# The first tile of a weight unit takes the pass with the weight's rest as a second sweep, in the state-space units and the ffn up-projections

## The chip, the cores and the metric

The kernel runs on one core of a Trainium2 chip. The metric is the device time of one execution in microseconds (us), lower is better; several executions give a median. A profile is one further execution with the hardware profiler on.

## What is computed

Two blocks of two layers each on 512 tokens of width 1024, all in float32. The first block puts 16 learned tokens ahead of the 512 (528 in all), and runs a state-space mixer, a feed-forward part (ffn), attention and a second ffn. The second block has two attention layers of other kinds. The change touches the mixer of the first layer and the up-projections of both ffn parts:

```
z, xbc, dt_raw = split(u @ w_in, ...)                # mixer: z, x, B, C from one projection
xbc = silu(causal_dwconv(xbc, conv_w, conv_b))
...                                                  # chunked scan over heads, gate, norm
return hg @ w_out                                    # mixer: output projection (called s below)

h = causal_dwconv(u @ w_up, conv_w, conv_b)          # ffn
g, val = split(h, 2)
return (silu(g) * val) @ w_down
```

## The kernel before

**Three products for one.** TensorE (PE) multiplies values rounded to a shorter float format, and each operand is carried as a rounded high part and a rest. A product is the sum of three: high weight by high input, high weight by the input's other part, rest of the weight by high input. The helper `three` issues them one after another, for each of the k slices of 128 rows and for each half of the columns:

```
mm(out_, r32(ah), r32(bh), start=start, stop=False)      # L720: high weight, high input
mm(out_, r32(ah), r32(b), start=False, stop=False)       # L721: high weight, other input
return mm(out_, r32(a), r32(bh), start=False, stop=stop) # L722: weight's rest, high input
```

**Units of weight.** Weights come in units of 128 x 2048 values through a ring. SyncE (SP) loads a unit. ScalarE (ACT) makes its high part (L1410, semaphore `high_full`). GpSimd (POOL) subtracts that from the raw unit and so makes the rest, in four instructions (L2490 and, inside the mixer, L2499; semaphore `rest_full`). There are two slots each for raw, high and rest. ACT starts on unit h + 2 when PE has closed the last tile of unit h. A unit serves two output tiles of 8 k slices (z, x, the B and C pair, the ffn up-projections), or four tiles of 4 k slices (s). An output tile is a PSUM tile (PS, PD) that VectorE (DVE) or ACT reads.

**Order of the work.** In the mixer all engines walk one list of steps (`ssd_order`), PE in `pe_step`; projections of the next group of heads and output tiles of the last one (steps s, j = 0 to 7, 4 to a unit) stand between the steps of the scan. The step C closes the B and C pair's unit; the steps s with j = 4 and j = 5 come right behind it, and then a step `spread` (L875), which waits for ACT's `carry` (L1507). DVE runs the convolutions (L1924, L1930, L1933) in the same list's order. The ffn stages go through `project_units`: units 0 to 2 of the first half take the raw input, with the argument `ready` for unit 0; units 3 to 10 take a normalised input, with `ready` for unit 3, whose k slices wait one by one for POOL (L2508).

**Where PE waits.** `unit_ready` makes PE wait for `rest_full` ahead of every unit, in the mixer ahead of every tile. `acquire` and `ssd_acquire` wait for a free PSUM tile.

Of the kernel before, what the change touches and what calls it, by code (L numbers as in the profile page):

```python
# [19 lines left out]
P = 128  # L20
# [204 lines left out]
def build(nc, x_in, stream, down, params_in, tables_in, out):  # L225
    ctx = ExitStack()
    with ctx:
# [463 lines left out]
        def _(pe):  # L691
# [26 lines left out]
            def three(out_, a, ah, b, bh, start, stop):  # L718

                mm(out_, r32(ah), r32(bh), start=start, stop=False)  # L720
                mm(out_, r32(ah), r32(b), start=False, stop=False)  # L721
                return mm(out_, r32(a), r32(bh), start=False, stop=stop)  # L722

            def project(stage, it, per, j, r, k_n, mcol, moving, high=None, ready=None, within=None, tile=None, of_k=None):

                if tile is None:
                    tile = ssd_tile(j) if stage == "ssd" else tile_of(stage, j)
                width = moving.shape[2]
                v0 = first_column(width)
                cut = lambda w: w[:, 0:k_n * (DK * P if k_n == DK else SLOT) // k_n].rearrange("p (k m) -> p k m", k=k_n)  # L730
                w = cut(rest_slot(H0[stage] + r) if high is not None else ring[:, slot_of(stage, r), :])
                for k in of_k or range(k_n):
                    if within and k == k_n - 1:
                        within()
                    if ready:
                        pe.wait_ge(ready[0], (ready[1][k] if isinstance(ready[1], list) else ready[1] + k) + 1)
                    for a, b in pieces(width):
                        out_, first, last_ = tile[:, v0 + a:v0 + b], k == 0, k == k_n - 1
                        if high is None:
                            last = mm(out_, w[:, k, mcol:mcol + P], moving[:, k, a:b], start=first, stop=last_)  # L740
                        else:
                            wh = cut(high_slot(H0[stage] + r))
                            last = three(out_, w[:, k, mcol:mcol + P], wh[:, k, mcol:mcol + P], moving[:, k, a:b],
                                         high[:, k, a:b], first, last_)
                return last

            def unit_ready(stage, it, r):
                if stage in RUN_OF:
                    done, value = rest_done(H0[stage] + r)
                    pe.wait_ge(done, it * R + value)  # L750
                else:
                    pe.wait_ge(w_ready[slot_of(stage, r)], 16 * it + 16 * (nth_plain(stage, r) // R + 1))

            def project_units(stage, units, moving, high=None, ready=None, within=None):

                first = units[0] if isinstance(units, range) else 0
                for r in units if isinstance(units, range) else range(units):
                    unit_ready(stage, 0, r)
                    for m in range(2):
                        acquire(pe, stage, 0, 2 * R, 2 * r + m)  # L760
                        new = r == first and m == 0
                        project(stage, 0, 2 * R, 2 * r + m, r, KD, m * P, moving, high, ready if new else None,
                                within if new else None).then_inc(ps_full, 1)

            HALVES = [(0, LH), (LH, L)]
            Bs, Btok, S_ = ssd["Bs"], ssd["Btok"], ssd["S"]
# [14 lines left out]
            def pe_step(what, g, j):  # L781
# [20 lines left out]

                elif what in ("B", "C", "x", "z"):
                    unit = SSD_UNIT[what, g, j]
                    unit_ready("ssd", 0, unit)
                    ssd_acquire(M)
                    mcol = P if what == "C" else P * (j % 2)
                    first = (sem("u0_full"), 0) if (what, g) == ("B", 0) else None
                    project("ssd", 0, 1, M, unit, KD, mcol, uT, uh, first).then_inc(ps_full, 1)

                elif what == "s":
                    unit = SSD_UNIT[what, g, j]
                    unit_ready("ssd", 0, unit)
                    ahead = 3 if g == GROUPS - 1 else 0

                    def channels(n, of_k=None):
                        return project("ssd", 0, 1, M + n, unit, 4, P * ((j + n) % 4), x_of(g), y_high(g),
                                       (sem("yn_full"), 4 * g) if j == n == 0 else None, of_k=of_k)

                    if j >= ahead:  # L820
                        ssd_acquire(M)
# [103 lines left out]
            def ffn_pe(i):  # L925
                n = ffn_width(i)
                for half, part in enumerate("ab"):
                    if half == 0:
                        project_units(f"ffn{i}{part}", range(FIRST), uT[:, :, 0:n], uh[:, :, 0:n],
                                      (u_full, U_BASE[f"ffn{i}"]), lambda: stats(f"ffn{i}", n))  # L930
                        project_units(f"ffn{i}{part}", range(FIRST, DK), ul2[:, :, 0:n], uh2[:, :, 0:n],
                                      (sem("n_full"), 8 * i))
                    else:
                        project_units(f"ffn{i}{part}", DK, ul2[:, :, 0:n], uh2[:, :, 0:n])
                    stage = f"down{i}{part}"
                    acts_ready = (sem("act_full"), DK * (2 * i + half))

                    def body(it, count):
                        for r in range(count):
                            unit_ready(stage, it, r)  # L940
                            acquire(pe, stage, it, R, r)
                            project(stage, it, R, r, r, DK, 0, *(ffn[x][:, :, META - SKIP if i else 0:n] for x in ("act", "acth")),
                                    acts_ready if r == 0 else None).then_inc(ps_full, 1)
                    body(0, 8)
# [3 lines left out]
            def tokens_major(stage, n_units, moving, high, tokens):  # L948

                for r in range(n_units):  # L950
                    unit_ready(stage, 0, r)
# [273 lines left out]
            pe.wait_ge(sem("pe_in"), 1)  # L1225
            for which, stage in enumerate(("ck", "cv")):
                for hid in range(2):
                    unit_ready(stage, 0, hid)
# [95 lines left out]
                if u == 4:  # L1324
                    last.then_inc(sem("no_full"), 1)

            unit_ready("od_z", 0, 3)
            late_gate(0)
            for n in range(2):
                acquire(pe, "oout", 0, 2, n)  # L1330
# [1462 lines left out]
```

## Time and profile before

| | us |
|---|---|
| median of 3 runs | 2307.72 |
| lowest, highest | 2302.77, 2310.04 |
| the profiled execution's own time | 2307.89 |
| its span, first to last instruction | 2306.1 |

The mean granted TensorE clock of the profiled execution is 0.991 of full speed. Between span and time lie 1.8 us of start and end. In the rows a name such as `PE PS L720` is engine, tile written and line. `PEld` is PE's loading of weights, which runs beside its matmuls. `DVEq`, `ACTq`, `SPq` are sequencers. "issue" is time in which the engine waited for nothing that the profile shows. Matmuls overlap in the rows: one is shown as 0.28 us long while the next starts 0.12 us later.

### The profile page before, as it was taken

What the parts mean: (1) busy time and instruction counts of PE and PEld (TensorE: products, weight loads), DVE (VectorE), ACT (ScalarE), POOL (GpSimd) and SP (SyncE); (2) the same over time, 40 slices, a digit from 0 to 9 for tenths busy, and PEclk for the clock granted to TensorE, in tenths of its full rate; (3) what the DMA queues carried; (4) which work ended last, traced back from release to release, by engine and by line L of the source; (5) the groups of instructions that cost most, each with busy time, mean ns of one, the idle gap of its engine ahead of it and who ended that gap; (6) DMA issues with size and microseconds to landing.
All of it is one profiled execution on the core that took longest, in us unless ns stands there. A gap on an engine that the chain in (4) does not pass through costs nothing.

```text
span 2306.1 us, 38488 instructions
## 1 busy us (share of the span) xinstructions
PE 2212.1 (96%) x15924; PEld 1935.8 (84%) x15924; DVE 1240.1 (54%) x1874; ACT 905.4 (39%) x1447; POOL 1006.1 (44%) x924
## 2 busy tenths in 40 slices
PE   8999999889999999999998999999999999999997
PEld 7898988889999999985698989987786577886666
DVE  6776777868527734344369716743214641115763
ACT  4564645533223233346433312333113532126762
POOL 4445444565555540032246555544344234334751
PEclk9999999999999999999999999999999999999999
DMA  4211122122222222220022222222222012350000
GB/s 164 77 72 66 64 74 74 37 74 92 76 99 92 75 100 97 87 74 1 1 92 74 75 102 102 85 77 92 92 92 100 28 56 90 99 179 38 24 15 37
DMA packets 29372, 175.59 MB, mean 76 GB/s; under 512 B 3984, under 2 KB 4496, under 8 KB 12304
## 3 DMA queue, kind: packets, MB, share of 16 engines
q1 hardware_dynamic: 29200, 173.14, 21.3%
q8 instruction: 126, 2.06, 0.4%
q14 instruction: 46, 0.38, 0.0%
HBM read 166.71 MB, written 2.10 MB: 73 GB/s over the span
## 4 chain that ended last, share of the span: by engine, by line
PE 77%; DVE 9%; issue 4%; ACT 3%; POOL 3%; DVEq 2%; SPq 1%; DMA 0%; ACTq 0%; POOLq 0%
PE PS L720 19%; PE PS L721 19%; PE PS L722 19%; POOL ring_r L2490 2%; DVE arena L1933 2%; PE PS L1029 2%; PE PS L1273 2%; PE PC L1293 2%; PE PD L1319 2%; PE PD L720 1%; PE PD L721 1%; PE PD L722 1%; DVE arena L2151 1%; PE PD L1059 1%; DVEq L408 1%
## 5 line engine op out<-in xcount | busy, mean ns | idle before, releaser
L722 PE MATMUL PS<-arena_r,ring_r 128*128 128x264 f32 (+2 forms) x3520 | 1076.9, 306 | 0.0
L2490 POOL TENSOR_TENSOR ring_r<-ring,arena_r 128x512 fp32r<-128x512 f32 (+1 forms) x456 | 596.4, 1338 | 803.6 <-ACT arena_r L1410 803.6
L722 PEld LDWEIGHTS PS<-arena_r,ring_r 128*128 128x128 f32 x3520 | 667.5, 190 | 30.1
L720 PE MATMUL PS<-arena_r,arena_r 128*128 128x264 f32 (+2 forms) x2160 | 654.1, 303 | 17.0 <-POOL arena_r L2508 6.2
L721 PE MATMUL PS<-arena_r,arena_r 128*128 128x264 f32 (+2 forms) x2160 | 647.6, 300 | 0.0
L720 PE MATMUL PS<-arena_r 128*128 128x264 f32 (+3 forms) x1552 | 488.1, 315 | 11.7 <-POOL ring_r L2490 5.1
L1410 ACT ACTIVATE arena_r<-ring 128x2048 fp32r<-128x2048 f32 (+1 forms) x144 | 258.5, 1795 | 499.8 <-PE PS L722 452.6
L720 PEld LDWEIGHTS PS<-arena_r,arena_r 128*128 128x128 f32 x2160 | 409.1, 189 | 41.2 <-issue 9.8
L721 PE MATMUL PS<-uT_r,arena_r 128*128 128x264 f32 (+2 forms) x1360 | 429.9, 316 | 0.0
L721 PEld LDWEIGHTS PS<-arena_r,arena_r 128*128 128x128 f32 x2160 | 409.7, 190 | 13.2 <-issue 0.5
L720 PEld LDWEIGHTS PS<-arena_r 128*128 128x128 f32 x1552 | 295.0, 190 | 33.5 <-POOL ring_r L2490 6.0
L721 PEld LDWEIGHTS PS<-uT_r,arena_r 128*128 128x128 f32 x1360 | 259.2, 191 | 16.8 <-issue 0.5
L2499 POOL TENSOR_TENSOR ring_r<-ring,arena_r 128x512 fp32r<-128x512 f32 x128 | 181.7, 1446 | 160.3 <-ACT arena_r L1410 159.5
L2091 DVE TENSOR_TENSOR hT<-hT,PS 128x512 f32<-128x512 f32 (+2 forms) x56 | 38.8, 693 | 239.7 <-PE PS L722 239.4
L2151 DVE SCALAR_TENSOR_TENSOR arena<-arena,par 128x528 f32<-128x528 f32 (+1 forms) x176 | 158.9, 903 | 13.1
L1539 ACT ACTIVATE arena<-PS 128x528 f32<-128x528 f32 (+1 forms) x76 | 46.0, 605 | 252.3 <-PE PS L722 252.0
L1839 DVE TENSOR_TENSOR arena<-PS,sd 128x512 f32<-128x512 f32 (+1 forms) x46 | 32.0, 697 | 171.6 <-PE PS L722 171.1
L2148 DVE TENSOR_SCALAR arena<-arena,par 128x528 f32<-128x528 f32 (+1 forms) x88 | 79.1, 899 | 67.6 <-ACTq L408 63.6
L2650 POOL TENSOR_SCALAR arena<-arena 128x128 f32<-128x128 f32 (+3 forms) x128 | 78.7, 627 | 68.4 <-DVE arena L2440 68.1
L722 PE MATMUL PD<-arena_r,ring_r 128*128 128x264 f32 (+1 forms) x336 | 97.3, 289 | 0.0
L1933 DVE SCALAR_TENSOR_TENSOR arena<-arena,par 128x528 f32<-128x528 f32 x72 | 79.3, 1101 | 5.9 <-issue 0.5
L1737 ACT ACTIVATE arena<-arena 128x128 f32<-128x128 f32 (+3 forms) x128 | 71.1, 556 | 27.5 <-DVEq L408 22.8
(389 smaller groups left out, 3038.9 us busy)
## 6 DMA issues: line engine op xcount, KB each, us to landing
ring<-stream SPq DMA_DIRECT2D x130, 1024.0 KB, 4.8
ring<-down SPq DMA_DIRECT2D x32, 704.0 KB, 4.0
hT<-x_in SPq DMA_DIRECT2D x4, 528.0 KB, 7.6
arena<-tables SPq DMA_DIRECT2D x4, 512.0 KB, 3.8
arena<-arena SPq DMA_DIRECT2D x16, 128.0 KB, 2.4
out<-uT SPq DMA_DIRECT2D x4, 512.0 KB, 2.8
par<-params SPq DMA_DIRECT2D x1, 1634.5 KB, 14.1
arena<-arena SPq DMA_DIRECT2D x8, 136.0 KB, 3.5
```

The costliest lines, as they stand in the source:

```text
L720: mm(out_, r32(ah), r32(bh), start=start, stop=False)
L721: mm(out_, r32(ah), r32(b), start=False, stop=False)
L722: return mm(out_, r32(a), r32(bh), start=False, stop=stop)
L1029: return mm(sb_z(u, e)[:, a:a + rhs.shape[1]], w, rhs, start=False, stop=True, skip_group_check=True)
L1410: A(r32(high_slot(h)[:, 0:width]), raw_slot(h)[:, 0:width], ACT.Copy).then_inc(sem("high_full"), 1)
L1737: A(x, x, ACT.Exp, bias=od["nm"][:, n % 4, i:i + 1], scale=-1.0, accum_out=od["rs"][:, n % 4, i:i + 1])
L1933: last = V.scalar_tensor_tensor(cv, raw[:, k:k + L], w(k), cv, ALU.mult, ALU.add)
L2148: V.tensor_scalar(out_, ffn[raw][:, 0:width], w(0), b, ALU.mult, ALU.add)
L2151: last = V.scalar_tensor_tensor(out_, ffn[raw][:, k:k + width], w(k), out_, ALU.mult, ALU.add)
L2490: last = G.tensor_tensor(r32(low[:, cut]), raw[:, cut], split(high[:, cut]), ALU.subtract)
L2499: last = G.tensor_tensor(r32(low[:, cut]), raw[:, cut], split(high[:, cut]), ALU.subtract)
L2650: last = G.tensor_scalar(x, x, od["rs"][:, n % 4, i:i + 1], od["gates"][:, 6 * t + 3 * e + 1 + b, a:a + 1], ALU.mult, ALU.mult)
```

## The change

In a tile that "opens" its unit, PE waits for the unit's high part alone, runs the two products with the high weight over all k slices, then waits for the rest and runs the third product over all k slices in a second sweep into the same PSUM tile. It does so for B of groups 1 to 3, every first x and z tile of a unit, s with j = 4, and the first tile of every ffn up-projection unit other than one that gets `ready`. The other tiles keep the order of three; tiles that don't open a unit lose their wait for the rest, except in the stages outside the mixer and the up-projections, which keep `rest_ready` ahead of a unit. The down-projections, attention projections and the second block are not changed.

```diff
+                wh = cut(high_slot(H0[stage] + r)) if high is not None else None
                 for k in of_k or range(k_n):
...
                     for a, b in pieces(width):
                         out_, first, last_ = tile[:, v0 + a:v0 + b], k == 0, k == k_n - 1
+                        x = moving[:, k, a:b]
                         if high is None:
...
+                        elif opens:
+                            mm(out_, r32(wh[:, k, mcol:mcol + P]), r32(high[:, k, a:b]), start=first, stop=False)
+                            mm(out_, r32(wh[:, k, mcol:mcol + P]), r32(x), start=False, stop=False)
                         else:
...
+                if opens:
+                    if within:
+                        within()
+                    rest_ready(stage, it, r)
+                    for k in range(k_n):
+                        for a, b in pieces(width):
+                            last = mm(tile[:, v0 + a:v0 + b], r32(w[:, k, mcol:mcol + P]), r32(high[:, k, a:b]), start=False,
+                                      stop=k == k_n - 1)
                 return last
...
+            def rest_ready(stage, it, r):
+                done, value = rest_done(H0[stage] + r)
+                pe.wait_ge(done, it * R + value)
+
+            def high_ready(stage, it, r):
+                pe.wait_ge(sem("high_full"), it * R + H0[stage] + r + 1)
...
                 for r in units if isinstance(units, range) else range(units):
-                    unit_ready(stage, 0, r)
+                    sweeps = stage.startswith("ffn") and not (ready and r == first)
+                    (high_ready if sweeps else rest_ready)(stage, 0, r)
...
                     unit = SSD_UNIT[what, g, j]
-                    unit_ready("ssd", 0, unit)
+                    opens = what == "B" and g > 0 or what in ("x", "z") and j % 2 == 0
+                    if (what, g) == ("B", 0):
+                        rest_ready("ssd", 0, unit)
+                    elif opens:
+                        high_ready("ssd", 0, unit)
...
-                    unit_ready("ssd", 0, unit)
                     ahead = 3 if g == GROUPS - 1 else 0
+                    opens = j % 4 == 0
+                    if opens:
+                        (high_ready if j else rest_ready)("ssd", 0, unit)
```

How it moves instructions, at two places of PE's order. Only PE's order changes; the other engines issue what they issued, in the same order. In the rows, arena_r_52 is the high weight, ring_r_49 the weight's rest, arena_r_51, uT_r_50 and arena_r_53 the inputs; what stands in brackets is what the row waits for.

PE in the mixer, group 0's output tile s with j = 4, right behind step C, before:

```order
L722 MATMUL PS<-arena_r_52,ring_r_49 128x264
L720 MATMUL PS<-arena_r_51,arena_r_52 128x264 [waits ssd_free1,rest_full]
L721 MATMUL PS<-arena_r_51,arena_r_52 128x264
L722 MATMUL PS<-arena_r_51,ring_r_49 128x264
L720 MATMUL PS<-arena_r_51,arena_r_52 128x264
```

and with the change:

```order
L722 MATMUL PS<-arena_r_52,ring_r_49 128x264
L744 MATMUL PS<-arena_r_51,arena_r_52 128x264 [waits ssd_free1,high_full]
L745 MATMUL PS<-arena_r_51,arena_r_52 128x264
L744 MATMUL PS<-arena_r_51,arena_r_52 128x264
...
L754 MATMUL PS<-arena_r_51,ring_r_49 128x264 [waits rest_full]
L754 MATMUL PS<-arena_r_51,ring_r_49 128x264 x7
L720 MATMUL PD<-arena_r_51,arena_r_52 128x264 [waits ssd_free2]
```

The wait for `rest_full` has moved behind the tile's 16 products with the high weight, and the tile behind it (into PD) waits for its PSUM tile alone.

PE in the first ffn, from the second sweep of unit 2's first tile to the start of unit 3, with the change:

```order
L754 MATMUL PS<-arena_r_52,ring_r_49 128x264 [waits rest_full]
L754 MATMUL PS<-arena_r_52,ring_r_49 128x264 x15
L720 MATMUL PS<-arena_r_52 128x264 [waits ps_free1]
L721 MATMUL PS<-uT_r_50,arena_r_52 128x264
...
L720 MATMUL PS<-arena_r_53,arena_r_52 128x264 [waits n_full,ps_free0,rest_full]
L721 MATMUL PS<-arena_r_53,arena_r_52 128x264
```

Unit 3 still waits for its rest ahead of its first matmul, as it did.

## Rows read from the trace of the kernel before

**Rows 1.** The page: span, PE's busy time, and the chain's shares by engine

```profile
span 2306.1 us, 38488 instructions
PE 2212.1 (96%) x15924; PEld 1935.8 (84%) x15924; DVE 1240.1 (54%) x1874; ACT 905.4 (39%) x1447; POOL 1006.1 (44%) x924
PE 77%; DVE 9%; issue 4%; ACT 3%; POOL 3%; DVEq 2%; SPq 1%; DMA 0%; ACTq 0%; POOLq 0%
```

**Rows 2.** PE's waits for weight rests, whole span: us in total, times, longest

```profile
PE PS L720 <- POOL ring_r L2490: 8.4, 4, 3.3
PE PS L720 <- POOL ring_r L2499: 6.7, 4, 3.3
```

**Rows 3.** Timeline, PE: start, us, instruction, count, idle before it and its releaser

```profile
57.39 0.39 PE L720 MATMUL PS<-arena_r 128*128 128x264 f32 x1 [0.92 <-POOL ring_r L2499]
64.35 0.38 PE L843 MATMUL PD<-arena,par 16*128 16x32 f32 x2 [0.85 <-issue]
203.94 0.39 PE L720 MATMUL PS<-arena_r,arena_r 128*128 128x264 f32 x1 [1.27 <-POOL ring_r L2499]
211.19 0.47 PE L875 MATMUL PC<-acs_parts,pick 96*128 96x512 f32 x1 [1.14 <-ACT arena L1507]
311.60 0.39 PE L720 MATMUL PS<-arena_r,arena_r 128*128 128x264 f32 x1 [1.25 <-POOL ring_r L2499]
318.83 0.47 PE L875 MATMUL PC<-acs_parts,pick 96*128 96x512 f32 x1 [1.14 <-ACT arena L1507]
```

**Rows 4.** Timeline, PE: the other long waits for a rest, and unit 4's start

```profile
465.20 0.56 PE L720 MATMUL PS<-arena_r 128*128 128x264 f32 x1 [3.30 <-POOL ring_r L2499]
508.19 0.36 PE L720 MATMUL PS<-arena_r,arena_r 128*128 128x264 f32 x1 [1.75 <-POOL ring_r L2490]
526.60 0.36 PE L720 MATMUL PS<-arena_r,arena_r 128*128 128x264 f32 x1 [1.49 <-ACTq L410]
1221.05 0.39 PE L720 MATMUL PS<-arena_r,arena_r 128*128 128x258 f32 x1 [1.47 <-POOL ring_r L2490]
1575.47 0.50 PE L720 MATMUL PS<-arena_r 128*128 128x512 f32 x1 [1.86 <-POOL ring_r L2490]
```

**Rows 5.** Timeline, DVE, ahead of PE's starts at 64.35 and 211.19

```profile
60.30 3.33 DVE L1933 SCALAR_TENSOR_TENSOR arena<-arena,par 128x528 f32<-128x528 f32 x3
63.95 0.27 DVE L1967 COPY arena<-PS 128x128 f32<-128x128 f32 x1
202.71 0.71 DVE L1924 TENSOR_TENSOR arena<-PS,sd 128x528 f32<-128x528 f32 x1 [4.32 <-PE PS L722]
```

**Rows 6.** The chain in order of time, 202.5 to 226.3: start, us, what

```profile
209.16 1.28 ACT L1507
210.45 0.61 ACT arena L1507
211.19 0.47 PE PC L875
226.17 0.71 DVE arena L1924
```

**Rows 7.** Timeline, POOL: the rest of the unit that s with j = 4 opens

```profile
198.89 5.00 POOL L2499 TENSOR_TENSOR ring_r<-ring,arena_r 128x512 fp32r<-128x512 f32 x4 [17.41 <-ACT arena_r L1410]
```

**Rows 8.** Stretches: us, busy (instructions) of PE, PEld, DVE, ACT, POOL, clock, DMA

```profile
1576.70:1580.10 3.40, 3.40 (x9) 2.65 (x8) 1.09 (x2) 3.40 (x4) 0.97 (x1) 0.50 0.75 294
466.00:470.40 4.40, 4.40 (x21) 4.40 (x21) 2.28 (x4) 1.59 (x2) 3.75 (x3) 0.50 0.56 225
560.00:860.00 300.00, 300.00 (x2470) 300.00 (x2469) 159.34 (x169) 87.42 (x96) 151.03 (x120) 1.00 0.27 92
1245.00:1320.00 75.00, 75.00 (x623) 75.00 (x622) 59.33 (x63) 23.01 (x26) 39.12 (x26) 1.00 0.25 86
```

**Rows 9.** Timeline, PE in the last layer, and the stretch behind it

```profile
2099.93 0.52 PE L1293 MATMUL PC<-par,arena 128*128 128x128 f32 x3 [2.41 <-issue]
2099.93:2103.34 3.41, 3.41 (x35) 2.69 (x36) 2.70 (x10) 2.16 (x5) 1.27 (x2) 1.00 0.00 0
```

More of the change, by code:

```diff
@@ L722, in three, with project @@
                 return mm(out_, r32(a), r32(bh), start=False, stop=stop)
-            def project(stage, it, per, j, r, k_n, mcol, moving, high=None, ready=None, within=None, tile=None, of_k=None):
+            def project(stage, it, per, j, r, k_n, mcol, moving, high=None, ready=None, within=None, tile=None, of_k=None, opens=False):
                 if tile is None:
@@ L731, in project @@
                 w = cut(rest_slot(H0[stage] + r) if high is not None else ring[:, slot_of(stage, r), :])
+                wh = cut(high_slot(H0[stage] + r)) if high is not None else None
                 for k in of_k or range(k_n):
-                    if within and k == k_n - 1:
+                    if within and not opens and k == k_n - 1:
                         within()
@@ L738, in project @@
                         out_, first, last_ = tile[:, v0 + a:v0 + b], k == 0, k == k_n - 1
+                        x = moving[:, k, a:b]
                         if high is None:
-                            last = mm(out_, w[:, k, mcol:mcol + P], moving[:, k, a:b], start=first, stop=last_)
-                        else:
-                            wh = cut(high_slot(H0[stage] + r))
-                            last = three(out_, w[:, k, mcol:mcol + P], wh[:, k, mcol:mcol + P], moving[:, k, a:b],
-                                         high[:, k, a:b], first, last_)
-                return last
[L747 to L752, printed above, removed]
+                            last = mm(out_, w[:, k, mcol:mcol + P], x, start=first, stop=last_)
+                        elif opens:
+                            mm(out_, r32(wh[:, k, mcol:mcol + P]), r32(high[:, k, a:b]), start=first, stop=False)
+                            mm(out_, r32(wh[:, k, mcol:mcol + P]), r32(x), start=False, stop=False)
+                        else:
+                            last = three(out_, w[:, k, mcol:mcol + P], wh[:, k, mcol:mcol + P], x, high[:, k, a:b], first, last_)
+                if opens:
[6 more added lines that the diff above has]
+                                      stop=k == k_n - 1)
+                return last
+            def rest_ready(stage, it, r):
[3 more added lines that the diff above has]
+                pe.wait_ge(sem("high_full"), it * R + H0[stage] + r + 1)
             def project_units(stage, units, moving, high=None, ready=None, within=None):
@@ L762, in project_units @@
                         project(stage, 0, 2 * R, 2 * r + m, r, KD, m * P, moving, high, ready if new else None,
-                                within if new else None).then_inc(ps_full, 1)
+                                within if new else None, opens=sweeps and m == 0).then_inc(ps_full, 1)
             HALVES = [(0, LH), (LH, L)]
@@ L808, in pe_step @@
                     first = (sem("u0_full"), 0) if (what, g) == ("B", 0) else None
-                    project("ssd", 0, 1, M, unit, KD, mcol, uT, uh, first).then_inc(ps_full, 1)
+                    project("ssd", 0, 1, M, unit, KD, mcol, uT, uh, first, opens=opens).then_inc(ps_full, 1)
                 elif what == "s":
                     unit = SSD_UNIT[what, g, j]
-                    unit_ready("ssd", 0, unit)
                     ahead = 3 if g == GROUPS - 1 else 0
+                    opens = j % 4 == 0
+                    if opens:
+                        (high_ready if j else rest_ready)("ssd", 0, unit)
                     def channels(n, of_k=None):
                         return project("ssd", 0, 1, M + n, unit, 4, P * ((j + n) % 4), x_of(g), y_high(g),
-                                       (sem("yn_full"), 4 * g) if j == n == 0 else None, of_k=of_k)
+                                       (sem("yn_full"), 4 * g) if j == n == 0 else None, of_k=of_k,
+                                       opens=opens and j > 0)
                     if j >= ahead:
@@ L939, in body @@
                         for r in range(count):
-                            unit_ready(stage, it, r)
+                            rest_ready(stage, it, r)
                             acquire(pe, stage, it, R, r)
@@ L950, in tokens_major @@
                 for r in range(n_units):
-                    unit_ready(stage, 0, r)
+                    rest_ready(stage, 0, r)
                     w = rest_slot(H0[stage] + r).rearrange("p (k m) -> p k m", k=KD)
@@ L1227, in _ @@
                 for hid in range(2):
-                    unit_ready(stage, 0, hid)
+                    pe.wait_ge(w_ready[slot_of(stage, hid)], 16 * (nth_plain(stage, hid) // R + 1))
                     acquire(pe, stage, 0, 2, hid)
@@ L1325, in odd_outputs @@
                     last.then_inc(sem("no_full"), 1)
-            unit_ready("od_z", 0, 3)
+            rest_ready("od_z", 0, 3)
             late_gate(0)
```

## The prediction

> **What bounds the kernel.** I read the page first, then PE's waits, then the timeline at each wait, and the chain last. The page has PE busy for 2212.1 of 2306.1 us, and PE holds 77% of the chain [rows 1]. So about 94 us of idle is all that a change which leaves PE's matmuls as many as they are can win, and only the part that PE spends waiting for POOL's rest of a weight is aimed at. In PE's waits that part is 8 waits and 15.1 us: four behind L2490, four behind L2499 [rows 2]. The timeline says where they are. Three lie in tiles that now open their unit with the high weight alone: 0.92 us at 57.39 (z of group 0), 1.27 us at 203.94 (s with j = 4, group 0) and 1.25 us at 311.60 (the same tile of group 1) [rows 3]. The other five, 11.7 us of the 15.1, are not touched. At 465.20 (3.30 us) ffn unit 0 starts, which gets `ready`; at 508.19 and 1221.05 (1.75 and 1.47 us) the two units 3, which get `ready` too; at 1575.47 (1.86 us) and in the one of 3.3 us that is the longest behind L2490 stand stages of the second block [rows 2, 4]. The second ffn unit that starts late, unit 4 at 526.60, waits for ACT to free its PSUM tile, not for a rest [rows 4]. Behind it the first ffn runs without a gap: 300.00 of 300.00 us busy from 560 to 860, and the second one 75.00 of 75.00 from 1245 to 1320 [rows 8]. A unit there has its rest in time with or without the change. So the most that can be won directly is 0.92 + 1.27 + 1.25 = 3.44 us, 0.15% of the time.
>
> **The change part by part.**
>
> *Instructions.* PE issues the same matmuls with the same weight loads. 63 tiles open a unit: 19 of 8 k slices and 4 of 4 in the mixer, 40 of 8 in the two ffn parts. That is 59 x 48 + 4 x 24 = 2,928 matmuls in a new order. DMAs, ACT, DVE and POOL keep theirs, and POOL's rest and SP's loads hang on semaphores that move with POOL and ACT, not with PE's start. Waits fall away at the tiles that don't open a unit; tile borders show no gap in the busy stretches [rows 8], so these are worth nothing.
>
> *The wait at 57.39.* PE starts z 0.92 us earlier. The high half of that tile is 32 matmuls of 300.00 / 2470 = 0.1215 us each [rows 8], 3.9 us, which covers the 0.92 us that the rest is late. But PE's next step is at 64.35, and it had waited 0.85 us there already [rows 3]. What it waits for is DVE's copies, of which the last starts at 63.95, and DVE comes to them straight from the convolutions at 60.30 [rows 5]. None of that reads z. PE waits 1.77 us instead of 0.85. Worth 0 at the end.
>
> *The waits at 203.94 and 311.60.* The rest is in work from 198.89 for 5.00 us, to 203.89 [rows 7]. The tile has 16 matmuls with the high weight, 1.94 us, so a start at 202.67 reaches the rest's wait at 204.6, after it is done. Locally the whole 1.27 us is won. Then PE runs two tiles s, 48 matmuls or 5.83 us, and comes to the spread at 211.19, where it waited 1.14 us for ACT's carry [rows 3]. That carry is L1507 at 210.45, behind a table load at 209.16 [rows 6], and in the list's order ACT comes to both only behind the silu of step C. C's convolution on DVE starts at 202.71, released by PE's last matmul of C [rows 5], ahead of s and not moved by the change. So the spread stays at 211.19 and PE waits 1.14 + 1.27 = 2.41 us in one piece. The same holds at 311.60 and 318.83, where the wait of 1.14 us becomes 2.39 [rows 3]. Worth 0 at the end, twice. Next late is what was late before: C's convolution.
>
> *The new order inside a tile.* No row has it. Nearest are the stretches of the old order: 0.1215 us a matmul of 264 columns, and 75.00 / 623 = 0.1204 us at 257 columns on average [rows 8]. Less the columns at 2.4 GHz (110.0 and 107.1 ns) that leaves 11.5 and 13.3 ns, an overhead that differs by 1.8 ns between two stretches of one order. I take 0 for the new order, since two of its three steps (same weight again, other half of the columns) are in the old order as well, and 1.8 ns either way as the ends: an estimate of 2,928 x 1.8 ns = 5.3 us up or down.
>
> *The longer waits and the clock.* PE now idles 2.4 us in one piece at two places. The granted clock can fall after such a piece: after 1.86 us at 1575.47 it was 0.50 from 1576.70 to 1580.10, after 2.41 us at 2099.93 it stayed 1.00 [rows 4, 8, 9]. At 0.50, the level of 1.2 GHz, a matmul takes 4.40 / 20 = 0.22 us from start to start (21 starts in the stretch [rows 8]) against 0.1215. A low stretch as long as the one in the row, 3.4 us, does 15.5 matmuls where 28 would fit: 12.5 x 0.1215 = 1.5 us lost. PE is on the chain from 211.19 to 226.17 [rows 6], so it would reach the end. The ends are 0 and 2 x 1.5 = 3.0 us. I take 0, as the nearest row in length is the one of 2.41 us.
>
> *The sum* is 0 on the profiled execution's 2307.89 us, which is 2306.1 us of span and 1.8 us around it. The median of the runs is 2307.72, 0.2 us less. I forecast **2307.9 us**, no change.
>
> **The rivals.** About 0.3%, 6.9 us, is what a measurement of this kernel can tell from no change; the three runs lie 7.3 us apart.
>
> 1. *The clock falls at one or both merged waits: slower.* The place is the matmuls behind 211.19 and 318.83, the price 1.5 us each, so 2309.4 or 2310.9. It decides from the point where a wait of 2.4 us lowers the clock. For it speaks the 1.86 us that did [rows 4, 8], against it the 2.41 us that did not [rows 9]. The Trainium skill, page "TensorE: Matmul & The Clock Gate", section "HAM oscillation — how this bites in real kernels", says that a wait between two bursts of matmuls can put the engine back to its lower rate, so that the next burst starts slow. By that rule the change would end slower by these 1.5 to 3.0 us; the trace agrees at 1575.47 and does not at 2099.93.
>
> 2. *The waits that go do reach the end: faster.* The time is 2307.9 - 3.4 = 2304.5. For it speaks that PE has 77% of the chain [rows 1]. Against it stand the waits behind each place, which begin later than the tile that moves and end on DVE and ACT [rows 3, 5, 6].
>
> 3. *The new order has its own price, over all 2,928 matmuls.* It passes what can be measured at 6.9 us / 2,928 = 2.4 ns a matmul, above the 1.8 ns that the rows bound. Slower, this ends near 2313, at the bound of 5.3 us; faster, near 2302.6.
>
> That the change does not do what it says can be set aside: PE's order has 63 waits for a unit's high part, each with a second sweep behind it.
>
> **How the numbers follow.** No change at 2307.9 has a chance of 0.62, the clock 0.20, the waits that reach the end 0.08, the order's price 0.05 slower and 0.05 faster. The first three stay within 0.3%. The clock together with part of the order's price, and the waits together with a gain from the order, can pass it, as can the order alone with a price a little above my bound: 0.06 slower, 0.06 faster, so 0.88 the same. The range spans the first three cases, 2304.5 to 2310.9, and 1.5 us more on either side, 2303 to 2312.4, since a median of a few runs that lie 7.3 us apart can be off by that much and since part of the order's price falls there. Left out are the ends of that price.
>
> **What would show it.** In the profile of the changed kernel the waits of PE behind L2499 should be down to the one of 3.3 us at 465, and those behind POOL's line for the other rests as many as before. PE's waits for ACT's carry at the two spreads should be about 2.4 us, and the one ahead of the step after z about 1.8. The spreads should start where they did, at 211.2 and 318.8, unless the granted clock shows 0.50 behind one. The long stretches of the ffn should hold as many matmuls in as many us. The prediction is wrong if a spread starts a microsecond or more earlier, if a stretch of the ffn has another mean start-to-start time, or if ffn units 3 no longer wait for a rest.

## The result and the profile after

| | before | with the change |
|---|---|---|
| median, us | 2307.63 (22 runs) | 2312.59 (22 runs) |
| lowest, highest | 2302.77, 2314.59 (one run of 5485 us left out) | 2307.92, 2317.73 |
| ratio, 95% interval | 1 | 1.0018 [1.0011, 1.0025] |
| profiled execution: span, mean granted clock | 2306.1, 0.991 | 2312.2, 0.986 |

The time moved by 0.18%, inside the 0.3% that was forecast as no change. But the interval does not reach down to 1: the changed kernel is a little slower, and the median of 2312.59 lies above the range's end of 2312.4.

The page of the changed kernel, the lines that answer to [rows 1]:

```profile
span 2312.2 us, 38446 instructions
PE 2220.1 (96%) x15924; PEld 1942.4 (84%) x15924; DVE 1239.0 (54%) x1874; ACT 904.9 (39%) x1447; POOL 1005.8 (43%) x924
PE 78%; DVE 8%; issue 4%; ACT 3%; POOL 3%; DVEq 2%; SPq 1%; DMA 0%; POOLq 0%; ACTq 0%
```

There are as many matmuls as before, but PE is busy 8.0 us longer: it is not more work but work at a lower clock (0.986 on average against 0.991). PE's waits of the changed kernel (us in total, times, longest), which answer to [rows 2], with the ones that grew:

```profile
PE PC L894 <- ACT arena L1526: 12.1, 7, 2.8
...
PE PS L720 <- POOL ring_r L2509: 7.3, 4, 2.2
...
PE PS L720 <- POOL ring_r L2518: 3.3, 1, 3.3
...
PE PD L862 <- issue: 1.8, 1, 1.8
```

The three waits for a rest in the mixer are gone: four behind POOL's line there became one. The wait for ACT's carry grew from 9.1 to 12.1 us, the one ahead of the step after z from 0.85 to 1.8. The timeline of the changed kernel shows where, as [rows 3] did:

```profile
64.04 0.37 PE L862 MATMUL PD<-arena,par 16*128 16x32 f32 x2 [1.77 <-issue]
...
211.09 0.48 PE L894 MATMUL PC<-acs_parts,pick 96*128 96x512 f32 x1 [2.68 <-ACT arena L1526]
...
320.32 0.47 PE L894 MATMUL PC<-acs_parts,pick 96*128 96x512 f32 x1 [2.70 <-ACT arena L1526]
```

The first spread starts where it did (211.09 against 211.19): all that was won ahead of it is waited for at it. The second starts 1.5 us late (320.32 against 318.83), so that time was lost between the two. Three stretches of the changed kernel, each shortly behind one of these waits (columns as in [rows 8]; the number ahead of the last two is the granted clock):

```profile
65.00:68.40 3.40, 3.40 (x17) 2.95 (x16) 1.37 (x7) 3.18 (x7) 1.90 (x2) 0.50 0.14 22
211.70:215.10 3.40, 3.40 (x18) 3.40 (x18) 3.09 (x5) 0.92 (x3) 2.19 (x2) 0.51 0.70 246
321.00:324.40 3.40, 3.40 (x18) 3.40 (x17) 3.09 (x5) 0.85 (x3) 2.10 (x2) 0.50 0.69 246
```

and the same places in the kernel before:

```profile
65.00:68.40 3.40, 2.31 (x20) 1.94 (x18) 1.22 (x6) 3.00 (x7) 2.21 (x2) 1.00 0.12 17
211.80:215.20 3.40, 3.40 (x29) 3.35 (x29) 3.09 (x5) 0.95 (x3) 2.23 (x2) 1.00 0.70 246
321.10:324.50 3.40, 3.40 (x30) 3.36 (x29) 3.13 (x5) 1.44 (x5) 0.66 (x1) 1.00 0.67 282
```

Behind each spread PE does 18 matmuls in 3.40 us instead of 29 or 30, at 1.2 GHz instead of 2.4. 12 x 0.1215 us is 1.5 us each. The convolution of the next B was at 226.17 before [rows 6], and the same step of the group behind it at

```profile
333.79 0.71 DVE L1924 TENSOR_TENSOR arena<-PD,sd 128x528 f32<-128x528 f32 x1 [3.02 <-PE PD L722]
```

In the changed kernel the two stand at

```profile
227.63 0.71 DVE L1943 TENSOR_TENSOR arena<-PS,sd 128x528 f32<-128x528 f32 x1 [3.12 <-PE PS L754]
...
336.83 0.71 DVE L1943 TENSOR_TENSOR arena<-PD,sd 128x528 f32<-128x528 f32 x1 [3.11 <-PE PD L754]
```

which is 1.46 and 3.04 us late: 1.5 us for each of the two low stretches. The one behind the step after z costs nothing: PE was busy for 2.31 of those 3.40 us before and now fills its idle time there. In the ffn nothing changed. The changed kernel's stretches, to hold beside the last two of [rows 8]:

```profile
560.20:860.20 300.00, 300.00 (x2470) 300.00 (x2469) 159.09 (x169) 87.34 (x96) 151.10 (x120) 1.00 0.27 92
1245.30:1320.30 75.00, 75.00 (x624) 75.00 (x624) 59.38 (x63) 22.98 (x26) 39.31 (x26) 1.00 0.24 86
```

### The profile page after: what moved, and what is told of

Same layout as the page of the kernel before. It is cut to its first block, busy times and chain, and to the rows that moved or that the text cites. A ratio compares the mean times of both kernels' runs of the same rounds, so it can differ in the third digit from the quotient of the medians.

```text
span 2312.2 us, 38446 instructions
## 1 busy us (share of the span) xinstructions
PE 2220.1 (96%) x15924; PEld 1942.4 (84%) x15924; DVE 1239.0 (54%) x1874; ACT 904.9 (39%) x1447; POOL 1005.8 (43%) x924
## 4 chain that ended last, share of the span: by engine, by line
PE 78%; DVE 8%; issue 4%; ACT 3%; POOL 3%; DVEq 2%; SPq 1%; DMA 0%; POOLq 0%; ACTq 0%
PE PS L720 15%; PE PS L721 15%; PE PS L722 15%; PE PS L744 4%; PE PS L745 4%; PE PS L754 4%; POOL ring_r L2509 2%; PE PS L1292 2%; PE PS L1048 2%; PE PC L1312 2%; PE PD L1338 2%; DVE arena L1952 2%; PE PD L720 1%; PE PD L1078 1%; PE PD L721 1%
## 5 line engine op out<-in xcount | busy, mean ns | idle before, releaser
L722 PE MATMUL PS<-arena_r,ring_r 128*128 128x264 f32 (+2 forms) x2640 | 827.3, 313 | 0.0
L722 PEld LDWEIGHTS PS<-arena_r,ring_r 128*128 128x128 f32 x2640 | 501.7, 190 | 30.3
L720 PE MATMUL PS<-arena_r,arena_r 128*128 128x264 f32 (+3 forms) x1552 | 481.2, 310 | 11.4 <-POOL arena_r L2527 6.4
L721 PE MATMUL PS<-arena_r,arena_r 128*128 128x264 f32 (+3 forms) x1552 | 475.7, 306 | 0.0
L720 PE MATMUL PS<-arena_r 128*128 128x264 f32 (+3 forms) x1280 | 409.2, 320 | 9.6 <-POOL ring_r L2509 4.1
L721 PE MATMUL PS<-uT_r,arena_r 128*128 128x264 f32 (+2 forms) x1088 | 352.3, 324 | 0.0
L720 PEld LDWEIGHTS PS<-arena_r,arena_r 128*128 128x128 f32 x1552 | 294.6, 190 | 34.6 <-POOL arena_r L2527 7.9
L721 PEld LDWEIGHTS PS<-arena_r,arena_r 128*128 128x128 f32 x1552 | 295.4, 190 | 13.2 <-issue 0.5
L720 PEld LDWEIGHTS PS<-arena_r 128*128 128x128 f32 x1280 | 243.4, 190 | 30.7 <-POOL ring_r L2509 5.0
L721 PEld LDWEIGHTS PS<-uT_r,arena_r 128*128 128x128 f32 x1088 | 207.4, 191 | 16.6 <-issue 0.2
L744 PE MATMUL PS<-arena_r,arena_r 128*128 128x264 f32 (+1 forms) x608 | 149.3, 284 | 1.6 <-ACTq L410 1.6
L745 PE MATMUL PS<-arena_r,arena_r 128*128 128x264 f32 (+1 forms) x608 | 149.2, 283 | 0.0
L744 PEld LDWEIGHTS PS<-arena_r,arena_r 128*128 128x128 f32 x608 | 114.7, 189 | 1.9 <-issue 1.8
L754 PE MATMUL PS<-arena_r,ring_r 128*128 128x264 f32 (+1 forms) x880 | 115.9, 284 | 0.0
```

The source lines that it names most:

```text
L744: mm(out_, r32(wh[:, k, mcol:mcol + P]), r32(high[:, k, a:b]), start=first, stop=False)
L745: mm(out_, r32(wh[:, k, mcol:mcol + P]), r32(x), start=False, stop=False)
L754: last = mm(tile[:, v0 + a:v0 + b], r32(w[:, k, mcol:mcol + P]), r32(high[:, k, a:b]), start=False, stop=k == k_n - 1)
```

## The experiments

The theory: the sweeps move three waits onto waits that stood next, and the longer idle piece is followed by a lower clock, 1.5 us of lost matmuls at each spread. The main rival: the swept order costs something itself, in all 2,928 matmuls; 5.0 us, the difference of the medians, over 2,928 is 1.7 ns each. All runs of a group were timed beside the kernel before on one chip.

**Only the three tiles whose waits moved are swept, or all others.** In both, the conditions on which a tile opens with a sweep are cut; the other tiles wait for their rest and keep the order of three. Of the first:

```diff
-                    sweeps = stage.startswith("ffn") and not (ready and r == first)
+                    sweeps = False
...
+                    sweep = opens and ((what, g, j) == ("z", 0, 0))
...
+                    sweep = opens and j > 0 and (g < 2)
```

The second has `!=` and `g >= 2` in these places and keeps the ffn's line.

> Only three tiles make the second sweep: z of group 0 and s with j = 4 of groups 0 and 1, the ones whose wait for a rest was seen. The clock theory (the waits merge into longer ones, and the clock falls behind them): as slow as the whole change, 3 to 5 us above the kernel before, 2311 to 2313, with a granted clock of 0.50 behind some of the starts at 65, 211 and 321 us. The order theory (4.6 us spread over 2,928 matmuls in the new order, 1.6 ns each): 96 matmuls of them here, so 0.2 us above before.

> Every tile of the change sweeps but those three, which wait for the rest first. The clock theory: the time of the kernel before, 2307 to 2308.5, and no granted clock of 0.50 between 60 and 330 us. The order theory: 2,832 of 2,928 matmuls keep the new order, so 4.5 us above before, 2312.

Measured: 2311.44 us for the three alone, ratio 1.0006 [0.9992, 1.0020]; 2310.32 for all others, 0.9995 [0.9983, 1.0008], beside 2310.11 for the kernel before. The three alone are 1.3 us above the kernel before, where I expected 3 to 5, and the intervals alone do not tell the two apart; the traces do. The three alone, its stretches behind the three waits and the two convolutions:

```profile
65.60:69.00 3.40, 3.21 (x14) 2.92 (x15) 1.43 (x8) 2.60 (x6) 1.31 (x2) 0.50 0.23 46
212.40:215.80 3.40, 3.40 (x18) 3.40 (x17) 2.78 (x5) 0.73 (x2) 1.71 (x2) 0.50 0.85 301
321.60:325.00 3.40, 3.40 (x18) 3.40 (x18) 2.71 (x4) 0.73 (x3) 1.56 (x2) 0.50 0.86 308
```

```profile
227.84 0.71 DVE L1945 TENSOR_TENSOR arena<-PS,sd 128x528 f32<-128x528 f32 x1 [3.10 <-PE PS L722]
...
336.89 0.71 DVE L1945 TENSOR_TENSOR arena<-PD,sd 128x528 f32<-128x528 f32 x1 [3.11 <-PE PD L722]
```

+1.67 and +3.10 us, as in the full change. All others swept, the same two steps:

```profile
226.11 0.71 DVE L1945 TENSOR_TENSOR arena<-PS,sd 128x528 f32<-128x528 f32 x1 [3.04 <-PE PS L754]
...
333.86 0.71 DVE L1945 TENSOR_TENSOR arena<-PD,sd 128x528 f32<-128x528 f32 x1 [3.07 <-PE PD L754]
```

-0.06 and +0.07, with the clock at 1.00 in all three stretches. So three tiles of 63 hold all of the mixer's loss.

**Only the ffn tiles are swept.** The mixer keeps the order of three, 40 tiles and 1,920 matmuls are swept.

```diff
+                    sweep = opens and (False)
...
+                    sweep = opens and j > 0 and (False)
```

> The second sweep in the ffn units alone, 40 tiles and 1,920 matmuls; the mixer as before. The clock theory: the time of before, 2307 to 2308.5. The order theory: 1,920 x 1.6 ns = 3.1 us above before, 2310.8. If the cost of the change sits in the stages behind the ffn, whatever sets it off, and comes from the ffn's own shift, this kernel shows it too.

Measured: 2308.82, ratio 0.9998 [0.9988, 1.0008]. 1,920 x 1.7 ns would be 3.3 us, a ratio of 1.0014, outside the interval. Its stretch of 300 us in the first ffn holds 2,470 matmuls, as before. The swept order has no price of its own that can be seen.

**The change, and idle time filled.** PE gets matmuls on constants, into a tile that the next step overwrites, ahead of the two spreads and of the step after z, so that it is not idle in one piece. First with 5 and 3 matmuls of 512 columns:

```diff
+                    busy(3, t[:, 0:BANK])
...
+                    if j == 2 and g in (1, 2):
+                        spare = SSD_M["s", g - 1, 6]
+                        ssd_acquire(spare)
+                        busy(5, ssd_tile(spare)[:, 0:BANK])
```

> The whole change, with idle matmuls of 0.43 us in the merged waits: 3 ahead of the step after z, 5 ahead of each of the two spreads, into a PSUM tile that the next tile clears. The clock theory: the granted clock stays at 1.00 from 60 to 330 us, the spreads start within 0.3 us of the kernel before, and the time falls back to that of before, 2307 to 2309. The order theory: nothing changes, 2312.

Measured: 2311.9, ratio 1.0008 [0.9997, 1.0019], and a miss of mine. A plain float32 matmul of 512 columns runs as two entries of 0.43 us, so five took 4.3 us where 2.7 were idle, and the spread began at 213.67, 2.5 us late. There is no low clock behind the three places, but the time says nothing. Then with 9 and 6 of 128 columns:

```diff
+                        mm(bank[:, 0:P], ones, prm("causal")[:, 0:P], start=True, stop=True)
...
+                    idle(6, t[:, 0:BANK])
...
+                        idle(9, ssd_tile(spare)[:, 0:BANK])
```

> The whole change, with the merged waits filled to size: 6 idle matmuls of 128 columns ahead of the step after z, 9 ahead of each spread. The run before it showed that one of 512 columns takes two entries of 0.43 us, so 0.22 us each are expected here, 1.3 and 2.0 us, less than the waits of 1.8 and 2.4. The clock theory: granted clock 1.00 from 60 to 330 us, the spreads start within 0.3 us of the kernel before, no time lost by 330 us, and in the median 2 to 3 us less than the whole change has. The rival, that the merged waits cost nothing and the loss sits elsewhere: 3 us behind the kernel before by 330 us as in the whole change.

Measured: 2309.19, ratio 1.0005 [0.9993, 1.0017], beside 2309.09. PE's timeline at the two spreads of this kernel, and the stretches behind them:

```profile
211.29 0.47 PE L904 MATMUL PC<-acs_parts,pick 96*128 96x512 f32 x1 [0.69 <-ACT arena L1536]
...
318.96 0.47 PE L904 MATMUL PC<-acs_parts,pick 96*128 96x512 f32 x1 [0.68 <-ACT arena L1536]
```

```profile
211.50:214.90 3.40, 3.40 (x28) 3.31 (x28) 3.02 (x6) 1.33 (x4) 2.62 (x3) 1.00 0.59 205
319.20:322.60 3.40, 3.40 (x28) 3.32 (x28) 3.02 (x6) 1.30 (x4) 2.57 (x3) 1.00 0.58 214
```

The spreads start where they did before, the clock stays at 1.00, and the two convolutions begin at 226.27 and 333.96, 0.10 and 0.17 us late instead of 1.46 and 3.04. The sweeps are all in this kernel; what differs is that PE idles 0.7 us in one piece instead of 2.7 and is busy in the rest of it. So the clock behind the merged wait is the mixer's loss, and the order is not.

**Idle time filled with work of the kernel's own.** The output tile s with j = 6 is moved ahead of the spread, in the changed kernel and in the kernel before. The tile with j = 7 takes its old place, and the place of j = 7, ahead of the spread two further on, stays empty:

```diff
-            order += through(g, {0: s[4] + s[5], 1: s[6], 2: s[7], 3: x0, 4: x1, 5: x2, 7: x3})
+            order += through(g, {0: s[4] + s[5] + s[6], 1: s[7], 3: x0, 4: x1, 5: x2, 7: x3})
```

> The whole change, and step s with j = 6 moved ahead of the spread in groups 0 and 1 (j = 7 takes its old place), so that its 24 matmuls, 2.9 us, fill the merged wait of 2.4 us with work of the kernel. The clock theory, with PE on the chain behind the spread: no granted clock of 0.50 at 211 and 321, the spreads 0.2 to 0.5 us later than before, and what follows 2.4 us earlier at each of the two places: 4 to 5 us below the kernel before, 2303 on a chip where that takes 2307.7. If PE is not what binds behind the spread: 0.

> The kernel before with only that step moved: s with j = 4 still waits 1.27 us for its rest, so the three tiles end 1.5 us behind the point where the spread could start. If the sweep is worth its 1.27 us once work is there to fill what it frees: 2.9 - 1.5 = 1.4 us won at each place, 2 to 3 us below before, and 2 to 2.5 us above the same move with the sweep. If the sweep is worth nothing even then: the same as that kernel.

Measured: 2315.03, ratio 1.0028 [1.0018, 1.0038], and 2315.55, 1.0029 [1.0019, 1.0039]. This fell: both are slower than the kernel before. PE's timeline at the spread that was to be filled and at the one two further on, in the changed kernel with s ahead, and at the latter in the changed kernel:

```profile
210.91 0.44 PE L894 MATMUL PC<-acs_parts,pick 96*128 96x512 f32 x1
...
218.62 0.77 PE L894 MATMUL PC<-acs_parts,pick 96*128 96x512 f32 x1 [3.09 <-ACT arena L1526]
```

```profile
219.01 0.40 PE L894 MATMUL PC<-acs_parts,pick 96*128 96x512 f32 x1
```

The first of the two, at 211.09 in the changed kernel, no longer waits, and there is no stretch at 0.50 right behind it. But PE now waits 3.09 us ahead of the other, which had the 24 matmuls of j = 7 in front of it, and the clock is low there:

```profile
218.10:224.80 6.70, 6.18 (x44) 5.41 (x45) 2.63 (x4) 3.82 (x7) 5.93 (x5) 0.50 0.01 2
```

The same happens in the next group (3.06 us at 329.72), and in the kernel before with s ahead (2.60 us, twice). So the move filled one wait and opened another as long two spreads on. Whether work that leaves no such hole behind would win the idle time is not tried.

**The two kernels a second time.** The kernel before, unchanged, and later the changed one, each timed and profiled again.

> The kernel before, unchanged, for a second profiled execution of it. If the 5.8 us that the changed kernel's profiled execution lost behind 560 us, in stages that the change leaves alone, come from where the low clock falls from one execution to the next, this one differs from the first by several us there too, with other stretches at 0.50. If they belong to the change: within 1 us of the first execution from 560 us to the end.

> The changed kernel unchanged, profiled a second time and timed against the kernel before on one chip. Theory (the three merged waits of 1.8 to 2.4 us at 64, 211 and 319 us are followed by the clock at 0.50 for 3.4 us): the stretches at 0.50 that begin near 65, 211.7 and 321 us are there again, at least two of the three, and the end of the mixer lies 1.5 to 4 us behind that of the kernel before; the ratio to before is 1.001 to 1.003. Rival (those stretches belong to one execution, as those behind 400 us do, which differ between two executions of the kernel before): none or one of the three is there, and the ratio is 0.999 to 1.001.

Measured: 2307.7 for the kernel before, 0.9994 [0.9982, 1.0006] of itself; 2311.39 for the changed one, 1.0011 [0.9998, 1.0024] beside 2307.97. The stretches behind the three waits of the changed kernel, second execution:

```profile
65.80:69.20 3.40, 3.05 (x15) 2.76 (x14) 1.63 (x8) 2.40 (x6) 1.10 (x1) 0.50 0.16 51
212.50:215.90 3.40, 3.40 (x18) 3.40 (x17) 2.85 (x5) 0.74 (x3) 1.80 (x2) 0.51 0.74 292
321.80:325.20 3.40, 3.40 (x18) 3.40 (x17) 2.71 (x4) 0.74 (x3) 1.64 (x2) 0.50 0.82 301
```

All three are there again, and the two convolutions are 1.86 and 3.37 us late. Elsewhere low stretches come and go: against its first execution, the second one of the kernel before is 2.69 us ahead at 480 us and 1.46 behind at the end, by the ends of the same ACT and DVE instructions. In the first two profiles the changed kernel is only 0.17 us behind at 480 us, because it has one stretch of 3.4 us at 0.50 between 400 and 480 and the kernel before has 10.2 us of them; nearly all of the 6 us between the two spans come later. So those 6 us are not all the change's.

**Sweeps where a rest is the last thing PE waits for.** If a wait must bind to be worth something, the sweep belongs elsewhere. First in front of the two longest waits for a rest, 465.20 [rows 4] and the 3.3 us behind L2490 [rows 2], which the timeline puts at 2039.50, with none in the mixer:

```diff
+                    sweeps = stage in ("ffn0a", "od_z") and r == 0
```

> No tile of the mixer is swept. Only the first tile of unit 0 of the first feed-forward up-projection and the first tile of unit 0 of the od block's z projection are, the two places where the trace of the kernel before shows TensorE waiting 3.3 us for a rest (465.20 and 2039.50 us) and where the low clock follows (0.50 for 6.8 us behind 464.0 and for 3.4 us behind 2040.9). Theory (idle of TensorE at a place where TensorE's own work sets the end is time; the waits under the mixer's sweeps were not such places, and cost a low clock once they were merged): both 3.3 us waits go or shrink to what the second sweep's rest still lacks (about 16 matmuls of 0.12 us are brought ahead, 2 us), so 4 to 6.6 us less, and up to 1.5 us for each place that no longer has the low clock: 2298 to 2304 where the kernel before has 2307.7. Rival A (the wait goes to the next thing that is late: the normalisation's statistics behind 465 and the compression behind 2039): the two waits shrink in the trace, other waits of like size stand within 60 us behind them, and the time is within 0.1% of before. Rival B (the wait for the rest is merged with another wait there too, and the low clock lasts as long or longer): 2308 to 2312.

Measured: 2309.41, ratio 1.0001 [0.9984, 1.0018]. Both tiles were the wrong ones. At 2039.50 unit 1 waits, and I had swept unit 0. At 465.20 the profile names POOL's rest as what came last, but with no wait for the rest ahead of the tile PE waits as long:

```profile
462.73 0.36 PE L744 MATMUL PS<-arena_r 128*128 128x264 f32 x1 [3.32 <-ACT arena_r L1431]
```

DVE's last read of that PSUM tile, in the kernel before and in this one:

```profile
464.18 0.70 DVE L1957 TENSOR_TENSOR hT<-hT,PS 128x528 f32<-128x528 f32 x1
```

```profile
461.71 0.70 DVE L1978 TENSOR_TENSOR hT<-hT,PS 128x528 f32<-128x528 f32 x1
```

In both kernels it ends 0.32 us ahead of PE's start (464.18 + 0.70 against 465.20; 461.71 + 0.70 against 462.73). That it is the free tile that PE waits for is read from this, not tried by itself. Then unit 1 of that z, alone and with the first tile of the ev block's q projection, the wait of 1.86 us at 1575.47 [rows 4], and nothing else swept:

```diff
+                    sweeps = (stage, r) == ("od_z", 1)
```

```diff
+                    sweeps = (stage, r) in (("od_z", 1), ("ev_qf", 0))
```

> One tile alone is swept: the first of unit 1 of the od block's z projection, in front of which TensorE waits 3.27 us for POOL's rest at 2039.50 in the kernel before (unit 0, swept in the kernel of the run before this one, has no wait of its own). The high weight of unit 1 is rounded by 2034.42, TensorE comes free at 2036.1, and its sixteen matmuls with the high weight take 16 x 0.23 = 3.7 us. Theory (here the rest is what is late, nothing else stands next in the way, and there is no second wait to be merged with): the wait of 3.27 us goes, no wait over 0.5 us stands in its place within 20 us, the clock at 0.50 behind 2040.9 (3.4 us long, 1.5 us of matmuls) goes with it, and the steps behind it up to 2090 us lie 3.0 to 5.0 us earlier beside the steps ahead of 2036 than they do in the kernel before; 2303 to 2305 where the kernel before has 2307.7. Rival (the weights of the stage come late from memory, so that what is won at unit 1 is waited for at the compression's weights or at its input): the wait goes, waits of 2 us and more appear between 2045 and 2100, and the time is that of the kernel before within 0.1%.

> As the run beside it, and the first tile of unit 0 of the ev block's first q projection is swept too, where TensorE waits 1.86 us for a rest at 1575.47. Its input is not complete: the seventh and eighth piece are written by VectorE at 1575.96 and 1580.96, and the statistics' sums, which TensorE must have taken before that tile ends, follow at about 1586. Theory (a wait that another one stands behind is worth nothing, as under the mixer's sweeps): the 1.86 us go from the waits for POOL, the wait ahead of the statistics or of the eighth piece grows by as much, the steps behind 1590 us lie where they do without this sweep, within 0.5 us, and the clock at 0.50 behind 1576 lasts as long or 3.4 us longer. Rival (the wait is time): the steps behind 1590 us lie 1.4 to 1.9 us earlier beside the steps ahead of 1570 than in the run beside it.

Measured: 2305.34, ratio 0.9991 [0.9979, 1.0003], and 2305.27, 0.9986 [0.9975, 0.9998], beside 2308.88. PE's wait in the kernel before, and VectorE's two reads in od z, of unit 0's second tile and unit 1's first, in the kernel before and with unit 1 swept:

```profile
2039.50 0.50 PE L720 MATMUL PS<-arena_r 128*128 128x512 f32 x1 [3.27 <-POOL ring_r L2490]
```

```profile
2036.26 0.69 DVE L1839 TENSOR_TENSOR arena<-PS,sd 128x512 f32<-128x512 f32 x1 [4.88 <-PE PS L722]
...
2046.94 0.69 DVE L1839 TENSOR_TENSOR arena<-PS,sd 128x512 f32<-128x512 f32 x1 [9.99 <-PE PS L722]
```

```profile
2036.28 0.69 DVE L1860 TENSOR_TENSOR arena<-PS,sd 128x512 f32<-128x512 f32 x1 [4.87 <-PE PS L722]
...
2041.85 0.69 DVE L1860 TENSOR_TENSOR arena<-PS,sd 128x512 f32<-128x512 f32 x1 [4.88 <-PE PS L754]
```

10.68 us became 5.57. The 5.1 us are the wait of 3.27, its restart, and the low clock that followed it. The clock there, before and with unit 1 swept:

```profile
2040.90:2044.30 3.40, 3.40 (x10) 2.67 (x9) 0.00 (x0) 0.00 (x0) 3.40 (x3) 0.51 0.92 381
```

```profile
2041.00:2044.40 3.40, 3.40 (x16) 2.78 (x15) 0.69 (x1) 0.63 (x1) 3.40 (x3) 1.00 1.01 426
```

The two spans, 2306.1 and 2301.8 us, differ by 4.3. The 5.1 us belong to this pair of executions: the distance between the two reads is 8.02 to 11.52 us in the twelve executions without this sweep (9.57 in the second one of the kernel before, with a wait of 2.20 us) and 5.57 and 5.54 in the two with it, so what the sweep wins there lies between 2.4 and 6.0 us. The ev tile added nothing. PE's timeline with it swept:

```profile
1579.55 0.80 PE L744 MATMUL PS<-arena_r 128*128 128x512 f32 x1 [4.20 <-DVE uT_r L1816]
```

The 1.86 us are gone, and PE waits 4.20 us for the eighth piece of the input: the mixer's story again. Behind it 6.8 us are run at 0.50, against 3.4 with the z tile alone, and between 1500 and 1800 us this execution loses 2.4 us to that one. The pair of edits is 0.14% faster than the kernel before, 3.2 us, by an interval that ends just below 1; with the z tile alone the interval still holds 1, and the trace carries the reading. By the medians, 3.5 and 3.6 us below the kernel before, one tile swept where nothing else is late next wins about as much as the 63 lose.

## Why the prediction was nearly right, and where it failed

- *Only three waits of 0.92, 1.27 and 1.25 us are touched*: right. The three are gone, and POOL's other waits stand.
- *Each is worth 0 at the end, because the next wait grows*: right, at all three places. The sizes were a little off. I said 1.77, 2.41 and 2.39; measured are 1.77, 2.68 and 2.70. PE gains 0.3 us more than the wait itself at each tile s, an amount that I had not taken into the sum.
- *The new order inside a tile, 0 with ends of 5.3 us*: right at 0, shown by the ffn tiles alone and by the filled kernel.
- *The clock behind the longer waits: "I take 0, as the nearest row in length is the one of 2.41 us"*: this step failed. The first rival is what happened. Its place, its price of 1.5 us for each spread and its sum of 3.0 us are what the trace shows (1.46 and 3.04 us). Its chance of 0.20 was too low, and it left out the third low stretch, behind the step after z, which cost nothing. 2310.9 would have been the better forecast. That the change stayed within 0.3% is no credit to the sum of 0: the 3.0 us that it left out are less than the 6.9 us that were called no change.

Why the row misled shows in the 14 profiled executions of all kernels here. The table counts how often a stretch at 0.50 begins between 1 us ahead of the matmul that ends a wait of PE and 2 us behind it:

| wait | us | followed by 0.50 |
|---|---|---|
| the two spreads, kernels without the sweeps there | 1.13 to 1.17 | 0 of 14 |
| the two spreads, merged (the changed kernel twice, the three alone) | 2.68 to 2.70 | 6 of 6 |
| spread two further on, s moved ahead, with and without sweeps | 2.60 to 3.09 | 3 of 4 |
| step after z, merged (the same and s ahead) | 1.76 to 1.83 | 4 of 4 |
| the row that I went by, at 2099.93 | 2.41 to 2.42 | 9 of 14 |

The 2.41 us at 2099.93 [rows 9] is a wait that all these kernels have, and in nine of the fourteen executions the clock did fall behind it. The one I had was one of the five others. I also took length alone as likeness. The row that spoke for the rival was no surer: the 1.86 us at 1575.47 is a wait of 1.82 to 1.89 us in thirteen of the fourteen, and in five of them the clock fell behind it. Why the clock fell behind every merged wait and only behind some of these is not shown. The Trainium skill, page "TensorE: Matmul & The Clock Gate", section "HAM oscillation — how this bites in real kernels", whose rule I had set beside that rival, says that a wait between bursts can send the engine back to its lower rate: the trace agrees at the 10 of 10 merged waits of the second and fourth line of the table, and only in part at the two rows that I had.

What stays open: the medians differ by 5.0 us in the first comparison and by 3.4 in the second, whose interval just holds 1, and 3.0 of it is shown in the mixer. The clocks of the timed runs bear this out without a profile. In the second comparison their mean is 0.9863 for the changed kernel (12 runs) and 0.9891 for the kernel before (23), which makes about 13 us more at 0.50, give or take 3, and the three stretches of 3.4 us in the mixer are 10.2 of them. With the three tiles alone the mean is 0.9868, with all others 0.9885, beside 0.9884 for the kernel before; in the filled kernel it is 0.9889 beside 0.9889. The rest of the 5.0 us may be the unequal low stretches in later stages, which differ between executions of one kernel by more than that. No run here tells it apart.

## What to carry to other kernels

A wait that is removed is worth something only if nothing else is late behind it; if the next wait takes it over, the two become one long idle piece, and on TensorE that piece can cost more than both did apart, because the clock is lower behind it. So look for the wait that ends last, sweep there alone, and check by leaving that one wait out whether the engine named is the one waited for. Work that is moved forward to fill a wait leaves a hole where it stood, so look there too. And before one row of a trace decides whether the clock falls, profile the same kernel a second time: the same wait was followed by a low clock in one execution and not in the next.

## What the runs showed of the hardware that was not expected

- PE's idle of 1.76 to 1.83 us at the step after z is followed by the clock at 0.50 in four of four executions, and the 0.82 to 0.88 us there without the sweep in none of eight.
- The same instructions get low stretches at different places: the kernel before has one at 1576.70 in one execution and none there in the other. A wait of 2.8 us at 418 has no stretch at 0.50 beside it in five of the fourteen, and has one in nine.
- A wait's length alone does not decide: the 2.41 us at 2099.93 went both ways, and the kernel before with s ahead has 2.60 us at 220.45 with no stretch at 0.50 beside it.
- A plain float32 matmul of 512 columns shows as two entries of 0.43 us at a clock of 1.00.
